# One small product and a memory-to-memory broadcast in place of eight products for the attention biases, and an earlier first load, in a hybrid SSM and attention layer

### What does this kernel compute?

```python
def rel_bias(dist, table):
    b = table[rel_bucket(dist)].astype(jnp.float32)     # (Q, K, heads)
    return jnp.moveaxis(b, -1, 0).reshape((N_KV_HEADS, GQA) + dist.shape)

def layer(x, c, p, table, ...):
    hn = rms_norm(x, p['g_pre_mix']) * (1.0 + sc1) + sh1
    u, q, k, v = split(hn @ p['w_in'])
    attn = attn_prompt(q, k, v, sinks, table)   # scores + rel_bias, softmax with sinks
    ssm_y, h_last = s5_scan(u, ...)             # 32 groups of 16 channels, 64 complex states each
    ...                                          # gelu and half-GLU, norms, w_out, hierarchical MoE
```

### What does the change do?

The bias rows of all heads come from one product (33 rows in, 8 heads out, 384 columns) between groups 0 and 1 instead of eight products ahead of group 0. VectorE moves one 8x384 tile out instead of eight of 128x384. That tile is stored to memory as one row of 12 KB at group 8, and at group 10 a transfer from memory to memory copies this row 128 times, into the place from which the biases were read before. SyncE waits for the small store ahead of that transfer, and at group 14, as before, for the rows ahead of the skewed read. The first quarter of `u` is now the stage's first load, and the inputs of the biases are loaded after the first weights.

```diff
 class AttentionBias:
+        self.row, self.bank = s.sb("row", [NH, BW]), bank[0:NH, 0:BW]
...
-    def store(self, sp, T, stored):
-        sp.wait_ge(self.moved, NH)
-        sp.dma_start(T["bias_rows"], self.rows[:, :, :].rearrange("p h m -> p (h m)")).then_inc(stored, 16)
-
-    def widen_and_move(self, nc, dve):
+    def mask(self, nc):
         nc.vector.memset(self.tab[NBUCKET:NBUCKET + 1, :], MASKED).then_inc(self.masked, 1)
-        dve.wait_ge(self.loaded, 32)
-        dve.wait_ge(self.masked, 1)
-        nc.vector.tensor_copy(self.wide[:, :, :], self.tab[:, :].unsqueeze(2).broadcast_to([NBUCKET + 1, NH, P])).then_inc(self.widened, 1)
-        for h in range(NH):
-            dve.wait_ge(self.done, h + 1)
-            nc.vector.tensor_copy(self.rows[:, h, :], self.banks[h % 2][:, 0:BW]).then_inc(self.moved, 1)
-
-    def spread(self, nc, pe):
-        pe.wait_ge(self.widened, 1)
-        for h in range(NH):
-            if h >= 2:
-                pe.wait_ge(self.moved, h - 1)
-            nc.tensor.matmul(self.banks[h % 2][:, 0:BW], self.wide[:, h, :], self.hot[:, :], start=True, stop=True).then_inc(self.done, 1)
+
+    def multiply(self, nc, pe):
+        pe.wait_ge(self.loaded, 32)
+        pe.wait_ge(self.masked, 1)
+        nc.tensor.matmul(self.bank, self.tab[:, :], self.hot[:, :], start=True, stop=True).then_inc(self.done, 1)
+
+    def move(self, nc, dve):
+        dve.wait_ge(self.done, 1)
+        nc.vector.tensor_copy(self.row[:, :], self.bank).then_inc(self.moved, 1)
+
+    def store(self, sp, T):
+        sp.wait_ge(self.moved, 1)
+        sp.dma_start(T["bias_row"], self.row[:, :]).then_inc(self.kept, 16)
+
+    def spread(self, sp, T, spread_out):
+        sp.wait_ge(self.kept, 16)
+        row = T["bias_row"].rearrange("h m -> (h m)")
+        sp.dma_start(T["bias_rows"], row.partition_broadcast(P)).then_inc(spread_out, 16)
...
 def s5: SyncE
-            bias.load(sp, T)
+            load_u(0)
             sp.dma_start(us[:, :, :], usv).then_inc(loaded, 16)
             sp.dma_start(ident[:, :], T["ident"]).then_inc(loaded, 16)
-            load_u(0)
             load_rec(0)
             load_rec(1)
...
             load_rec(3)
             load_w(0)
+            bias.load(sp, T)
             load_u(1)
             load_w(1)
-            bias.store(sp, T, bias_out)
...
+                if g == 8:
+                    bias.store(sp, T)
+                if g == 10:
+                    bias.spread(sp, T, bias_out)
                 if g == 14:
                     sp.wait_ge(bias_out, 16)
                     first.load_bias(sp, T)
 def s5: TensorE
-            bias.spread(nc, pe)
...
-                pe.wait_ge(*((y_out, g) if g else (bias.moved, NH)))
+                if g:
+                    pe.wait_ge(y_out, g)
...
                 if n == 0:
-                    pe.wait_ge(bias.moved, NH)
+                    pe.wait_ge(bias.moved, 1)
...
                 unflip(g)
+                if g == 0:
+                    bias.multiply(nc, pe)
 def s5: VectorE
-            bias.widen_and_move(nc, dve)
+            bias.mask(nc)
...
                     turn(g + 2)
+                if g == 0:
+                    bias.move(nc, dve)
```

More of the change, by code:

```diff
@@ L855, with __init__ @@
 class AttentionBias:
[L860 to L863, removed]
+    def __init__(self, s, bank):
+        self.tab, self.hot = s.sb("tab", [NBUCKET + 1, NH]), s.sb("hot", [NBUCKET + 1, BW])
+        self.row, self.bank = s.sb("row", [NH, BW]), bank[0:NH, 0:BW]
+        self.loaded, self.masked, self.done, self.moved, self.kept = (s.sem(n) for n in ("tab_loaded", "masked", "bias_done", "bias_moved", "bias_kept"))
     def load(self, sp, T):
@@ L955, in s5 @@
             [s.sem("w0"), s.sem("w1")], s.sem("mod_mm"), s.sem("mod_done"), s.sem("cleared"), s.sem("consts"), s.sem("folded"))
-        bias = AttentionBias(s, (ps_f, ps_y))
+        bias = AttentionBias(s, ps_f)
         blk = s.block()
@@ L2745 @@
 SCRATCH = {"mods": ((1 + DB, 6, D), F32), "smods": ((P, 2, D), F32), "cT": ((P, KD * 32), F32), "proj": ((TOK, INW), F32), "rec": ((NG, P, RECW), F32),
-           "hpre": ((P, NG * DB), F32), "r8": ((P, NG), F32), "y": ((TOK, SW), F32), "bias_rows": ((P, RB), F32),
+           "hpre": ((P, NG * DB), F32), "r8": ((P, NG), F32), "y": ((TOK, SW), F32), "bias_row": ((NH, BW), F32), "bias_rows": ((P, RB), F32),
            "attn": ((TOK, AW), F32), "attn_s": ((P, 2 * NKV * HD), F32), "x2": ((TOK, D), F32), "hn2": ((TOK, D + 4), F32), "acc": ((TOK + P, D), F32)}
```

### What did one profiled run look like?

One profiled execution on the slowest core, in us unless ns is written; L12 is line 12 of the kernel. 1 busy time (PEld: TensorE's weight loads), 2 busy tenths in 40 slices (PEclk: granted clock), 3 DMA queues, 4 the chain that ended last, 5 costly groups with the idle time before them and its releaser, 6 DMA issues. The chain is left out here.

```text
span 1610.1 us, 24720 instructions
## 1 busy us (share of the span) xinstructions
PE 1352.4 (84%) x7108; PEld 1029.4 (64%) x7109; DVE 1185.6 (74%) x2154; ACT 729.7 (45%) x1564; POOL 537.9 (33%) x719
## 2 busy tenths in 40 slices
PE   4899989979996879689999997179999999999910
PEld 1687777856664546467777775157777777777700
DVE  3799898846684767546666664668899888988738
ACT  2321212102342737533444342137777777777633
POOL 1105567642223860012112211134444444444300
PEclk8899999987997979889999998579999999999965
DMA  9412434449986642214433442875788888885597
GB/s 344 144 69 104 156 124 162 178 162 364 333 273 164 193 147 85 100 39 162 163 132 130 158 155 92 280 254 111 198 230 251 261 217 242 250 212 123 114 311 292
DMA packets 139063, 301.08 MB, mean 187 GB/s; under 512 B 22312, under 2 KB 79913, under 8 KB 136246
## 3 DMA queue, kind: packets, MB, share of 16 engines
q1 hardware_dynamic: 110742, 221.06, 39.8%
q0 software_dynamic: 20800, 61.13, 16.4%
q10 hardware_dynamic: 7448, 17.99, 3.2%
HBM read 317.05 MB, written 103.70 MB: 261 GB/s over the span
## 5 line engine op out<-in xcount | busy, mean ns | idle before, releaser
L2569 DVE TENSOR_TENSOR ex_w_lo<-ex_wgu,ex_w_hi 128x1024 fp32r<-128x1024 f32 x192 | 226.2, 1221 | 46.8 <-ACT ex_w_hi L2366 46.6
L2366 ACT ACTIVATE ex_w_hi<-ex_wgu 128x1024 fp32r (+1 forms) x192 | 192.4, 1055 | 42.7 <-issue 23.0
L2329 POOL DMA_INDIRECT scratch_acc<-ex_o,ex_to x48 | 95.9, 1999 | 253.6 <-DVE ex_o L2599 184.1
L116 PE MATMUL ex_ps_h<-ex_w_hi,ex_xT 128*128 128x512 f32 x384 | 156.3, 407 | 2.7 <-DVE ex_x_lo L2563 2.7
L116 PE MATMUL fr_ps_m<-fr_whi,fr_hl 128*128 128x512 f32 (+1 forms) x408 | 150.6, 369 | 7.3 <-DVE fr_io L598 4.4
L118 PE MATMUL ex_ps_h<-ex_w_hi,ex_x_lo 128*128 128x512 f32 x384 | 151.8, 395 | 0.0
L117 PE MATMUL ex_ps_h<-ex_w_lo,ex_xT 128*128 128x512 f32 x384 | 151.1, 393 | 0.0
L117 PE MATMUL fr_ps_m<-fr_wlo,fr_hl 128*128 128x512 f32 (+1 forms) x408 | 148.1, 363 | 0.0
L118 PE MATMUL fr_ps_m<-fr_whi,fr_hl 128*128 128x512 f32 (+1 forms) x408 | 147.5, 361 | 0.0
L1828 POOL TENSOR_SCALAR mx_st<-mx_st 128x1 f32<-128x1 f32 x68 | 29.4, 433 | 267.1 <-ACT mx_j L1872 151.4
L116 PE MATMUL mx_ps_m<-mw_hi,mx_hT 128*128 128x512 f32 x272 | 108.0, 397 | 4.1 <-issue 2.1
(11 more groups left out here) (454 smaller groups left out, 3388.0 us busy)
## 6 DMA issues: line engine op xcount, KB each, us to landing
ex_wgu<-in_w_exp_gate_dram SPq DMA_DIRECT2D x51, 1024.0 KB, 11.8
ex_wgu<-in_w_exp_up_dram SPq DMA_DIRECT2D x51, 1024.0 KB, 14.7
ex_wd<-in_w_exp_down_dram SPq DMA_DIRECT2D x51, 1024.0 KB, 11.1
scratch_rec<-fr_w SPq DMA_DIRECT2D x16, 1112.0 KB, 5.4
s_rec<-scratch_rec SPq DMA_DIRECT2D x32, 556.0 KB, 6.3
scratch_proj<-fr_io SPq DMA_DIRECT2D x17, 640.0 KB, 3.0
scratch_acc<-in_zeros_dram SPq DMA_DIRECT2D x18, 512.0 KB, 6.0
scratch_x<-mx_x SPq DMA_DIRECT2D x17, 512.0 KB, 2.7
```

The source lines that it names most:

```text
L116: nc.tensor.matmul(out, hi, w_hi, start=first, stop=False)
L2329: pool.indirect_dma_start(T["acc"], bass.IndirectOffsetOnAxis(to[:, t:t + 1], 0), o[:, t % 2, :], None, compute_op=ALU.add).then_inc(sem(" ...
L2366: A(w_hi[:, par, c * PW:(c + 1) * PW], wgu[:, bass.ds(slot * (KD * 2 * DE) + c * PW, PW)], ACT.Copy).then_inc(S["w_rounded"], 1)
L2569: vec.tensor_tensor(w_lo[:, par, c * PW:(c + 1) * PW], wgu[:, bass.ds(slot * (KD * 2 * DE) + c * PW, PW)], w_hi[:, par, c * PW:(c + 1) * P ...
```

### What were the times without the change?

| what | value |
|---|---|
| time before, median of 3 runs | 1610.88 us (1610.49 to 1613.52) |
| the profiled execution's own time | 1611.89 us |
| its span in the profile | 1610.1 us |
| mean granted clock of TensorE | 0.92 |
| PE busy | 1352.4 us (84%) |
| DVE busy | 1185.6 us (74%) |
| ACT busy | 729.7 us (45%) |
| POOL busy | 537.9 us (33%) |
| DMA moved | 301.08 MB, mean 187 GB/s |

### Did it help?

About level: a run takes 0.34% more time than it did.

The changed kernel took 1615.69 us (median of 19 runs) where the kernel before took 1609.95 us (median of 19 runs): a ratio of 1.0034, 95% interval 1.0020 to 1.0048, which is 5.5 us more (3.2 to 7.7).

The account below looks back on a forecast made before the run. TensorE's program order was taken to set the pace at the scan's start, with full DMA engines possibly limiting 400 to 430 us. From 1610.88 us, a 2.7 us gain gave 1608.2 us, 8 in 10 between 1603.8 and 1613.0.

Parts of the forecast that it names:

- The lead at the start: Scan start: without the eight bias products and with u issued earlier, TensorE's transposes come near 363.6 us, 5.7 us earlier.
- The new product and its copy: Put in later in the scan: about 1 us together, inside a pipeline with gaps, so counted as 0.3 us.
- the likeliest case: Whole kernel: a gain of 2.7 us, put between 2.06 us (transfers set the pace) and 5.4 us (they don't).
- The strongest way to the other side: SyncE waits at groups 10 and 14, records come late; half of 10.1 us lands, about 1616 us; slower had 0.14.
- full DMA engines would eat the lead: Up to 430 us: if transfers set the pace there, about 2.06 us of the 5.4 us survives.
- The clock: Scan start: TensorE at 0.50 until 379 us may rise no sooner without the products, so more runs slowly; no size given.

### Why was the prediction wrong?

The prediction named 1608.2 us (1603.8 to 1613.0), 2.7 us faster; the kernel took 1615.69 us against 1609.95, 0.34% slower (0.20 to 0.48%). The main cause, as far as the scan shows it: the early start was spent at once on a wait in VectorE's order, and the 1536 KB of bias rows, moved to channel group 10 of 32, delayed the records (each group's own constants, loaded just in time) of the groups behind them and cost the scan 3.3 us. Without that broadcast the scan's stretch, from its first load to the issue of the store of its small output `ys`, took 143.5 us, as in the kernel before; with it 146.7 us. So the wait used up the gain, and the broadcast made the loss. Places in the scan are counted below from its first load, and a group's place is where VectorE's scan of it starts, each from one profiled execution.

- **The lead at the start was over-sized.** The prediction put TensorE's first transposes 5.7 us earlier; counted from the stage's first load they came 3.84 us earlier (9.55 instead of 13.39 us). It let `u` alone end the wait of ScalarE's first gather. The gather's program also waits for the identity and `us`, which the change issues behind `u`, and in the changed kernel the wait ends with the identity, 8.80 us behind the first load instead of the 7.2 us that the prediction took. Of the 2.06 us by which `u` goes out sooner only 0.5 us were left; the other 3.4 us come from the products that TensorE no longer makes first.
- **The new product and its copy were priced at 0.3 us, by their length, and cost the whole lead.** They are short (0.81 and 0.55 us), but the copy stands ahead of group 1's scan in VectorE's order, and the product behind all of group 0 in TensorE's, most of which ran at a granted clock of 0.50. VectorE stood 4.95 us with group 1's states ready; group 1's scan came 1.6 us later than in the kernel before, and at group 3 both were level. With only the copy placed behind group 1's scan, group 1 came 5.5 us sooner, and the stretch fell from 146.7 to 142.8 us (1.2 us of that came only at groups 11 to 16, where the changed kernel's profile has a dip of the clock that this one has not); the kernel took 1.0003 of the time before (0.9983 to 1.0022) instead of 1.0034. The Trainium skill ("PSUM — Partial Sum Buffer", section "Engine vs sequencer instructions") says that VectorE's queue is strictly first in, first out; the trace agrees, with the 4.95 us.
- **The broadcast was priced at nothing in the likeliest case.** The prediction argued by bytes: no more are moved, they are only written later. But before, they left ahead of the fifth record, when four records had already been sent for and TensorE still ran at 0.50. At group 10 they stand in the one queue ahead of a quarter of `u`, weights and records, and each record is asked for only when its buffer comes free. The record directly behind them landed 8.3 us after its issue instead of 4.9 (8.3 to 8.8 us in the four kernels with these bytes ahead of it, 4.1 to 5.3 in the four without). The next records went out 3.2 us later (57.9 us behind the first load instead of 54.7), and TensorE waited 0.95 and 2.36 us for records. Leaving the broadcast out gave the 3.3 us back; moving the old kernel's store, out of on-chip memory, to the same place cost its scan 2.7 us; moving the broadcast to group 24, and the read behind it to group 31, took the loss from groups 10 to 15, made one of 2.4 us around group 25, and brought the whole time to 0.9987 of before (0.9968 to 1.0006). The Trainium skill ("DMA: Bandwidth & Descriptors", section "Queues, rings and completion order") says that each DMA engine consumes the descriptors of a ring in order; the record behind the 1536 KB, which landed after 8.3 us instead of 4.9, agrees.
- **The strongest way to the other side had the right transfer and size, and the wrong mechanism.** It let SyncE wait at groups 10 and 14 for the small store and the broadcast, for 1616 us. Neither wait shows: the broadcast was issued 0.04 us behind the record ahead of it, and landed at about 411 us, 13.6 us before the read of it went out. The records were late because the broadcast's bytes went ahead of them. That 1616 us lies next to the 1615.69 us measured is luck: it was added up from a wait that did not occur.
- **That full DMA engines would eat the lead was right in kind.** The prediction let the transfers of 400 to 430 us eat a part of the lead. With the copy moved and the broadcast left at group 10, a lead of 3.2 us at group 10 was 0.5 us at group 16. With copy and broadcast both moved, a lead of 2.9 us at group 3 still was only 0.9 us at the end, so the broadcast is not all that eats it; the other transfers' part was not tested alone. It is not simply a sum of bytes: loading 1 MB of `u` early, into a spell where the DMA engines ran dry (their share rose from 0.37 to 1.12 there), left the stretch at 146.7 us.
- **The clock did no harm at the start.** The prediction feared that it would rise no sooner without the products. It rose 20.9 us behind the first load instead of 24.3, in both kernels about 11 us behind the first transposes. What it did not look for came later: behind the wait of 2.36 us the granted clock of the changed kernel was 0.50 from about 419.6 to 423 us, where the kernel before stayed at 1.00. That is up to 1.7 us lost, an estimate: half of the 3.4 us. The kernel without the broadcast has such a dip too and lost nothing in its stretch, and the one with the copy moved has none behind a wait of 2.44 us; why it comes is open.

What stays open: 3.2 us of the 5.5 us lie in the scan's stretch, at the lower edge of the interval (3.2 to 7.7 us). The rest is not explained by any row. In whole times, either cause taken away by itself brought the kernel back to about the time before: 1.0003 with the copy moved, 0.9987 with the broadcast and the read behind it moved, against 1.0034. But not all whole times follow the stretch: the old kernel with its store at group 10 had 2.7 us more there and took 0.9989 of the time (0.9971 to 1.0008); with the broadcast alone moved the stretch was 1.6 us over before and the time 0.9987 (0.9968 to 1.0006); with copy and broadcast both moved the stretch was 0.9 us under before and the time 0.9971 (0.9951 to 0.9991). The costs don't add up either: of the changed kernel's stretch, moving the copy took away 4.0 us and moving the broadcast 1.6, but moving both only 4.1. The scan's causes are shown by the traces; how much of each reaches the end of the kernel is known only to about 3 us.

### What carries over to other kernels?

A short instruction put into an engine's order costs the wait for its operand, not its length: look at where its producer stands in the other engine's order, and at what stands behind it in its own. The same bytes cost differently by place in an in-order queue of loads that are asked for just in time; a large transfer that nobody needs soon belongs where the next loads are already on chip, not where the queue is full. A lead at the start of a pipelined stage should be followed group by group to the stage's end before it is counted.

### What was not expected of the hardware?

- A load's issue on SyncE took longer with more queued ahead of it: the same 2 x 512 KB of `u`, the last quarter, took 1.33 to 2.48 us to issue in the four kernels without the 1536 KB ahead of it, and 3.81 to 4.41 us in the four with them.
- A 12 KB row copied 128 times from memory to memory landed in 9.8 us, and 1536 KB stored from on-chip memory in 10.1 us; at group 10 they cost the scan 3.3 and 2.7 us.
- The eight bias products of the kernel before kept TensorE at work from 358.8 to 369.4 us, all of it at a granted clock of 0.50; the clock rose at about 380 us. In the changed kernel, without them, it rose at about 375 us, in both about 11 us behind the first transposes.
- The granted clock fell back to 0.50 for a little over 3 us, between 419 and 432 us of the span, in five of the eight profiles, each time at the end of a wait of TensorE of 2.06 to 2.75 us ahead of a record's products; in one more profile a wait of 2.44 us was followed by no such dip.
